# Where a modulation chunk is summed, and when its columns are taken, in a two-block transformer kernel

## The chip, the cores and the metric

One core of one Trainium2 chip runs the whole kernel. The metric is the device time of one execution in microseconds (us). The kernel before takes 2673.34 us (median of three runs, 2670.78 to 2675.28). The engines are TensorE (PE, matmuls; its weight loads are listed as PEld), VectorE (DVE), ScalarE (ACT), GpSimd (POOL) and SyncE (SP), which issues most DMAs.

## The reference, cut to what matters

The reference is a block of two transformer layers of width 1024 on 256 tokens, then a second block (a long convolution, a recurrent scan, a mixture of 16 experts). Everything is float32. What the change touches is the modulation: for each layer a vector of 6 x 1024 numbers is computed from the condition `c`, and shifts, scales and gates the layer.

```python
cond = jax.nn.silu(c)
for l in range(DEPTH):                       # DEPTH = 2
    mod = (cond @ ada_w[l] + ada_b[l])[:, None, :]
    shift_m, scale_m, gate_m, shift_f, scale_f, gate_f = jnp.split(mod, 6, axis=-1)
    h = rms_norm(x, norm_mix_g[l]) * (1.0 + scale_m) + shift_m
    ...                                      # projections, two attentions, gates
    x = x + gate_m * y                       # y: the output projection (w_out)
    h = rms_norm(x, norm_mlp_g[l]) * (1.0 + scale_f) + shift_f
    x = x + gate_f * (jnp.square(jax.nn.relu(h @ w_mlp_up[l])) @ w_mlp_down[l])
```

The second block has a modulation of the same kind, with weights `mod_w`.

## The kernel before, in words

The weights don't fit on the chip. The host lays each matrix out as chunks of (mostly) 2 MB, and SP loads them in one order, that of `weight_chunks` (L217), into a ring of four slots. Chunk n goes into the slot of chunk n-4. SP waits for the last job that lists chunk n-4 and only then issues the DMA (L2176); a chunk behind it in the order is issued after it. `Jobs` (from L341) holds the order of all PE jobs; a job is one PSUM bank (of eight) that PE fills and DVE or ACT empties, and `add(key, engine, chunks)` says which chunks it is the last to use.

A modulation vector is computed in chunks of 512 columns: 12 chunks for each of the modulations ("ada", 0), ("ada", 1) and ("mod", 0). Chunks come in three ways.

- On PE (`modulations`): four narrow matmuls side by side, then a second product. This is not changed.
- At places of layer 0 that `SUMMED_AT` and `COLUMNS_AT` list (L194, L196): DVE multiplies the chunk's weights by the condition and adds up the eight blocks of rows (`sums`, L2439: one tensor_scalar and seven scalar_tensor_tensor, 128x512 each), which leaves a 128x512 tile in SBUF. PE then adds up the 128 partitions and turns the row into columns (`summed_columns`, L2798): four matmuls with the tile's 128 columns as weights and a column of ones as the moving operand. DVE adds the bias (`biases`, L2461).
- Beside the MLP of both layers (`mlp_modulations`, L210): the same, with the chunks of the next modulation. In layer 0, chunks 2 to 8 of ("ada", 1) stand before the up chunks 0 to 6 (every second of 16 up steps), and chunks 0, 1 and 9 at the down steps 1, 3 and 5. In layer 1, chunks 4 to 8 of ("mod", 0) stand at the down steps 0 to 4.

The columns of a chunk are the last job that lists it, so they decide when its slot is free. An up step is 16 matmuls of 128x256 (32 records in the trace, two for each float32 matmul); a down step is 32 (64 records). PE runs the columns job of a step right after the step's matmuls. DVE runs, in a step, first the sums of that step, then the step's eviction, then the bias of the columns.

Order inside layer 0 (a: modulation chunk, d: down chunk): ... a8, up 6, up 7, d0, a0, d1, d2, a1, d3, d4, a9, d5, d6, d7. In layer 1 (m: chunk of the second block's modulation): ... up 7, m4, d0, m5, d1, m6, d2, m7, d3, m8, d4, d5, d6, d7.

In the head stage (L2610 on DVE, L2914 on PE) head h's scores, gates and the transposes of head h-1's weights follow each other on PE. DVE takes row maxima, forms the weights of head h-1, then the sums of that place, then every second head a norm (L2603), then the bias. The sums of chunk 11 of ("ada", 0) stand at head 7, their columns at place 8.

Of the kernel before, what the change touches and what calls it, by code (L numbers as in the profile page):

```python
# [13 lines left out]
P = 128  # L14
# [172 lines left out]
def side_modulations(l, turn):  # L187
# [4 lines left out]


SUMMED_AT = {("va", 0): ("ada", 0, 4), ("va", 1): ("ada", 0, 5), ("vb", 0): ("ada", 0, 6),  # L194
             0: ("ada", 0, 7), 1: ("ada", 0, 8), 3: ("ada", 0, 9), 5: ("ada", 0, 10), 7: ("ada", 0, 11)}
COLUMNS_AT = {("va", 1, 1): ("ada", 0, 4), ("vb", 0, 1): ("ada", 0, 5), ("vb", 1, 1): ("ada", 0, 6),  # L196
              1: ("ada", 0, 7), 2: ("ada", 0, 8), 4: ("ada", 0, 9), 6: ("ada", 0, 10), 8: ("ada", 0, 11)}


def summed_modulations(l, place):  # L200
# [9 lines left out]
def mlp_modulations(l, what, i):  # L210

    at = {0: {("up", 2 * n): 2 + n for n in range(7)} | {("down", 1): 0, ("down", 3): 1, ("down", 5): 9},
          1: {("down", n): 4 + n for n in range(5)}}[l]
    return [(*next_modulation(l), at[what, i])] if (what, i) in at else []


def weight_chunks():  # L217

    out = []

    def cols(name, array, l, c0, c1, rows=D, step=512):
        for n, c in enumerate(range(c0, c1, step)):
            out.append(((name, l, n), array, l, 0, rows, c, min(step, c1 - c)))

    def modulation_chunks(now):
        for name, nl, c in now:
            out.append(((name, nl, c), "ada_w" if name == "ada" else "mod_w_2", nl, 0, D, 512 * c, 512))

    def side(l, turn):
        modulation_chunks(side_modulations(l, turn))  # L230

    for c in ADA_ORDER:
        out.append((("ada", 0, c), "ada_w", 0, 0, D, 512 * c, 512))
    for l in range(DEPTH):
        side(l, MIX_NORM)
        cols("qk", "w_in", l, 0, 2048)
        cols("qkb", "w_in", l, 3072, 4608)
        for name, n, c0, c1 in (("va", 0, 2048, 2560), ("va", 1, 2560, 3072), ("vb", 0, 4608, 5120), ("vb", 1, 5120, 5376)):
            out.append(((name, l, n), "w_in", l, 0, D, c0, c1 - c0))
            modulation_chunks(summed_modulations(l, (name, n)))  # L240
        for turn in range(19):
            if turn < 8 and turn % 2 == 0:
                c = turn // 2
                out.append((("gates", l, c), "w_in", l, 0, D, 5376 + 512 * c, 512))
            if 10 <= turn < 18 and turn % 2 == 0:
                c = (turn - 10) // 2
                out.append((("wa", l, c), "w_branch_a", l, 0, D, 256 * c, 256))
            side(l, turn)
            modulation_chunks(summed_modulations(l, turn))
        out.append((("wb", l, 0), "w_branch_b", l, 0, 256, 0, D))  # L250
        cols("wo", "w_out", l, 0, D)
        side(l, MLP_NORM)
        for n in range(8):
            modulation_chunks(mlp_modulations(l, "up", 2 * n))
            out.append((("up", l, n), "w_mlp_up", l, 0, D, 512 * n, 512))
        for n in range(8):
            modulation_chunks(mlp_modulations(l, "down", n))
            out.append((("down", l, n), "w_mlp_down", l, 0, D_FF, 128 * n, 128))
    cols("hy", "w_in_2", 0, 0, 1536)
    cols("rw", "w_in_2", 0, 1536, 3328)  # L260
    out.insert(len(out) - 2, out.pop())
    out.extend((("hold", 0, k), None, 0, 0, 0, 0, 0) for k in range(4))
    cols("gates2", "w_in_2", 0, 3328, 5376)
    out.append((("hyp", 0, 0), "hy_proj_2", 0, 0, 512, 0, D))
    out.append((("rwp", 0, 0), "rw_proj_2", 0, 0, 512, 0, D))
    cols("wo2", "w_out_2", 0, 0, D)
    for e in range(N_EXP):
        for q in range(4):
            out.append((("w1", e, q), "exp_w1_2", e, 0, D, 512 * q, 512))
            out.append((("w3", e, q), "exp_w3_2", e, 0, D, 512 * q, 512))  # L270
        for q in range(4):
            out.append((("w2", e, q), "exp_w2_2", e, 0, D_EXP, 256 * q, 256))
    return out
# [63 lines left out]
class Jobs:  # L337


    def __init__(self):  # L340
# [10 lines left out]
        for l in range(DEPTH):  # L351
# [50 lines left out]
                add(("branchB", l, j), "v", [("wb", l, 0)] if j == 7 else [])  # L402
            for i in range(4):
                add(("wo", l, i), "v", [("wo", l, i // 2)] if i % 2 else [])
            add(("norm", "mlp", l), "s")
            self.modulations(side_modulations(l, MLP_NORM))
            for i in range(16):
                add(("up", l, i), "v", [("up", l, i // 2)] if i % 2 else [])
                for key in mlp_modulations(l, "up", i):
                    add(key, "v", [key])  # L410
                if i == 0:
                    self.modulations([])
                for step in context_steps(l, i):
                    self.context(*step)
            for j in range(8):
                add(("down", l, j), "v", [("down", l, j)])
                for key in mlp_modulations(l, "down", j):
                    add(key, "v", [key])

    def add(self, key, engine, chunks=()):  # L420
# [199 lines left out]
def build(nc, t, out):  # L620
# [26 lines left out]
    with ExitStack() as ctx:  # L647
# [1750 lines left out]
        def _(dve):  # L2398
# [62 lines left out]
            def biases(now):  # L2461

                for key in now:
                    to, bias = mod_target(*key, 1)
                    b = filled(dve, key)
                    free(v.tensor_tensor(to, b[:, 0:4].rearrange("p (a b) -> p a b", b=1), bias, ALU.add), key)

            def context(what, n):
                if what == "cT":
# [65 lines left out]
            for l in range(DEPTH):  # L2535
# [129 lines left out]
                for j in range(8):  # L2665
                    b = filled(dve, ("branchB", l, j))
                    if j >= 4:
                        dve.wait_ge(mix_ready, 8 * l + j - 3)
                    free(v.tensor_tensor(ar(A_WORK + SEQ * (j % 4), SEQ), b[:, 0:SEQ], ar(A_GATES + SEQ * (8 + j), SEQ), ALU.mult),
                         ("branchB", l, j))  # L2670
                    emptied(dve, ("branchB", l, j))
                    dve.sem_inc(gated, 1)
                for i in range(4):
                    b = filled(dve, ("wo", l, i))
                    for j in (2 * i, 2 * i + 1):
                        last = v.scalar_tensor_tensor(out=xT[:, j], in0=b[:, SEQ * (j % 2):SEQ * (j % 2) + SEQ],
                                                      scalar=mods[l % 2][:, 16 + j, 0:1], in1=xT[:, j], op0=ALU.mult, op1=ALU.add)
                    free(last, ("wo", l, i))
                amplitude(1, "norm_mlp_g", 32, 11)
                norm("mlp", l, xT, lambda k: amp[:, 1, k:k + 1], hT[:, 0])  # L2680
                modulations(side_modulations(l, MLP_NORM))
                for i in range(16):
                    mlp_sums(l, "up", i)
                    b = filled(dve, ("up", l, i))

                    dve.wait_ge(relu_ready, 16 * l + i + 1)
                    r = ar(A_QK + 512 * i, 512)
                    free(v.tensor_tensor(r, r, b[:, :], ALU.mult), ("up", l, i))  # L2688
                    biases(mlp_modulations(l, "up", i))
                    if i == 0:  # L2690
                        modulations([])
                    for step in context_steps(l, i):
                        context(*step)
                for j in range(8):
                    mlp_sums(l, "down", j)
                    b = filled(dve, ("down", l, j))
                    free(v.scalar_tensor_tensor(out=xT[:, j], in0=b[:, 0:SEQ], scalar=mods[l % 2][:, 40 + j, 0:1], in1=xT[:, j],
                                                op0=ALU.mult, op1=ALU.add), ("down", l, j))
                    biases(mlp_modulations(l, "down", j))
            second_vector(dve, chain, free, norm)  # L2700


# [3 lines left out]
        def _(pe):  # L2706
# [91 lines left out]
            def summed_columns(now, row_of):  # L2798

                for key in now:  # L2800
                    summed[0] += 1
                    b = start(key)
                    pe.wait_ge(mod_summed, summed[0])
                    for j in range(4):
                        mm = product(b[:, j:j + 1], [(row_of(key)[:, j * P:(j + 1) * P], col("ones"))])
                    finish(mm)

            def mlp_columns(l, what, i):
                summed_columns(mlp_modulations(l, what, i), lambda key: sum_row(l, key[2]))

            def side_columns(l, place):
                summed_columns(column_modulations(l, place), mod_row)
# [59 lines left out]
            for l in range(DEPTH):  # L2872
# [147 lines left out]
                for i in range(4):  # L3020
                    w = chunk(("wo", l, i // 2))
                    b = start(("wo", l, i))
                    for j in range(2):
                        o = 2 * (i % 2) + j
                        for k in range(KT):
                            mm = nc.tensor.matmul(b[:, j * SEQ:(j + 1) * SEQ], w[:, k, o * P:(o + 1) * P],  # L3026
                                                  ar(A_QK, 8, SEQ)[:, k] if i or j else mixed(k), start=(k == 0), stop=(k == KT - 1))
                    finish(mm)
                mean_of_squares("mlp", l, range(2))
                norm("mlp", l)  # L3030
                modulations(side_modulations(l, MLP_NORM))
# [110 lines left out]
```

## Time and profile before

| | before |
|---|---|
| median of 3 runs | 2673.34 us (2670.78 to 2675.28) |
| the profiled execution | 2677.31 us, its span 2675.5 us |
| PE busy | 2406.3 us (90%) |
| DVE busy | 947.7 us (35%) |
| ACT busy | 510.9 us (19%) |
| granted TensorE clock, mean | 0.932 |
| HBM read | 664.11 MB, 249 GB/s over the span |

Times inside the trace count from the start of the span. A busy share is an average over stages with different limits: the first block (up to about 1232 us) is mostly PE, the experts at the end read weights at 428 GB/s. An idle time in square brackets stands before an instruction, with the engine that ended it.

### The profile page before, as it was taken

The numbers are of one execution on the slowest core, as the hardware profiler recorded it, in microseconds if no ns is written. First come the engines' busy times: TensorE is split into PE (matmuls) and PEld (weight loads), VectorE is DVE, ScalarE is ACT, GpSimd is POOL, SyncE is SP. The second block draws the span as 40 slices with busy tenths as digits, with TensorE's granted clock in tenths as the row PEclk, the third lists the DMA queues.
The fourth block names the chain that finished last, engine by engine and source line by source line (L and its number), as shares of the span: only waits on it lengthen the run. The fifth ranks groups of instructions, "written<-read, shape, count | busy, mean of one in ns | idle before, by whom it ended". The sixth has DMA issues, their size and how long they took to land.

```text
span 2675.5 us, 39261 instructions
## 1 busy us (share of the span) xinstructions
PE 2406.3 (90%) x16714; PEld 1739.6 (65%) x16714; DVE 947.7 (35%) x1712; ACT 510.9 (19%) x1072; POOL 147.0 (5%) x142
## 2 busy tenths in 40 slices
PE   8999889999999899999999999998777777777776
PEld 6858678888858678887788998754433333333333
DVE  3757634322734522331577752231111111111112
ACT  2116310001116311001144521111000000000002
POOL 1310010000310020000000000100000000000000
PEclk9999899999999999999998999989787888878788
DMA  8346357546331354373100014679999999999998
GB/s 335 146 186 238 123 197 271 218 195 252 144 151 67 138 227 177 130 291 138 48 1 2 3 65 170 265 301 427 427 428 429 428 429 429 428 429 429 428 429 355
DMA packets 48783, 667.06 MB, mean 249 GB/s; under 512 B 5530, under 2 KB 5573, under 8 KB 7568
## 3 DMA queue, kind: packets, MB, share of 16 engines
q1 hardware_dynamic: 46928, 657.81, 60.1%
q0 software_dynamic: 1728, 7.38, 0.8%
q8 instruction: 102, 1.67, 0.3%
q14 instruction: 25, 0.20, 0.0%
HBM read 664.11 MB, written 1.05 MB: 249 GB/s over the span
## 4 chain that ended last, share of the span: by engine, by line
PE 66%; DMA 27%; DVE 5%; ACT 2%; issue 1%; DVEq 0%; SPq 0%
PE bank L2754 29%; PE bank L2730 22%; DMA arena<-exp_w 15%; DMA ring<-exp_w 11%; PE bank L2738 6%; PE bank L3026 2%; PE bank L2974 2%; DVE arena L2450 1%; PE bank L2742 1%; PE bank L1992 1%; DVE hT L2606 1%; PE bank L1887 1%; ACT arena L2376 0%; PE bank L2994 0%; PE bank L2771 0%
## 5 line engine op out<-in xcount | busy, mean ns | idle before, releaser
L2754 PE MATMUL bank<-hT,ring 128*128 128x256 f32 x2880 | 637.9, 381 | 3.7 <-ACT hT L2251 2.7
L2754 PEld LDWEIGHTS bank<-hT,ring 128*128 128x128 f32 x2880 | 545.3, 190 | 99.2 <-issue 21.2
L2738 PE MATMUL bank<-ring,arena 128*32 128x256 f32 (+1 forms) x2944 | 307.2, 566 | 126.5 <-DMA ring<-exp_w 112.9
L2738 PEld LDWEIGHTS bank<-ring,arena 128*32 128x32 f32 x2944 | 105.3, 127 | 298.5 <-issue 192.2
L2738 PE MATMUL bank<-arena 128*32 128x512 f32 (+1 forms) x1072 | 160.4, 732 | 79.3 <-DMA arena<-exp_w 78.5
L2754 PE MATMUL bank<-arena,ring 128*128 128x256 f32 x1024 | 225.2, 382 | 1.5 <-DVE arena L2688 1.5
L2730 PEld LDWEIGHTS bank<-vec,arena 128*128 128x128 f32 x1344 | 178.7, 213 | 71.9 <-issue 71.0
L2730 PE MATMUL bank<-arena 64*128 64x128 f32 (+4 forms) x1156 | 212.7, 385 | 4.4 <-ACT arena L1037 1.9
L2754 PEld LDWEIGHTS bank<-arena,ring 128*128 128x128 f32 x1024 | 194.9, 191 | 28.4 <-DVE arena L2688 1.9
L1623 DVE COPY arena<-bank 128x512 f32<-128x512 f32 x64 | 44.3, 692 | 466.6 <-PE bank L2738 466.6
L2730 PE MATMUL bank<-vec,arena 128*128 128x32 f32 (+2 forms) x1344 | 182.5, 288 | 3.4 <-DVE arena L2450 3.4
L2730 PEld LDWEIGHTS bank<-arena 64*128 64x128 f32 (+1 forms) x1156 | 140.4, 199 | 64.5 <-issue 48.2
L2738 PEld LDWEIGHTS bank<-arena 128*32 128x32 f32 x1072 | 35.5, 124 | 171.0 <-issue 149.8
L2566 DVE RECIPROCAL arena<-arena 128x512 f32<-128x512 f32 x28 | 93.9, 3353 | 63.6 <-ACT arena L2305 63.6
L2730 PE MATMUL bank<-hT,ring 128*128 128x256 f32 (+2 forms) x480 | 98.2, 361 | 0.0
L2730 PE MATMUL bank<-ring,hT 128*128 128x512 f32 (+1 forms) x256 | 97.4, 540 | 0.0
L2450 DVE SCALAR_TENSOR_TENSOR arena<-ring,hT,arena 128x512 f32<-128x512 f32 x126 | 94.7, 752 | 4.5
L2730 PEld LDWEIGHTS bank<-hT,ring 128*128 128x128 f32 x480 | 81.0, 190 | 15.5 <-issue 6.5
L1197 ACT ACTIVATE arena<-bank 128x512 f32<-128x512 f32 x64 | 38.2, 597 | 274.7 <-PE bank L2738 274.7
L2730 PE MATMUL bank<-ring 64*64 64x64 f32 x2432 | 90.3, 222 | 0.0
L2730 PEld LDWEIGHTS bank<-ring 64*64 64x64 f32 x2432 | 85.5, 137 | 4.5 <-issue 1.8
L2688 DVE TENSOR_TENSOR arena<-arena,bank 128x512 f32<-128x512 f32 x32 | 22.0, 688 | 167.2 <-ACT arena L2386 167.2
(344 smaller groups left out, 2190.9 us busy)
## 6 DMA issues: line engine op xcount, KB each, us to landing
ring<-exp_w SPq DMA_DIRECT2D x124, 2048.0 KB, 25.9
arena<-exp_w SPq DMA_DIRECT2D x65, 2048.0 KB, 26.4
ring<-w_in SPq DMA_DIRECT2D x38, 2048.0 KB, 8.0
ring<-ada_w SPq DMA_DIRECT2D x24, 2048.0 KB, 7.9
ring<-w_mlp_up SPq DMA_DIRECT2D x16, 2048.0 KB, 8.1
ring<-w_mlp_down SPq DMA_DIRECT2D x16, 2048.0 KB, 7.9
ring<-mod_w SPq DMA_DIRECT2D x12, 2048.0 KB, 7.7
ring<-w_out SPq DMA_DIRECT2D x6, 2048.0 KB, 7.6
```

Source lines behind the costliest of these rows:

```text
L1197: done(sc.activation(raw_row(2 * q), b[:, :], ACT.Identity), ("up1", k0, q))
L1623: done(v.tensor_copy(raw_row(2 * q + 1), b[:, :]), ("up3", k0, q))
L1887: nc.tensor.matmul(banks[par][:, p * 64:(p + 1) * 64], score_of("AK", 2 * at[0] + par)[:, p], vt[:, p, pars[par]], start=(p == 0), stop=False)
L1992: mm = nc.tensor.matmul(b[:, j * SEQ:(j + 1) * SEQ], w[:, k, o * P:(o + 1) * P], ar(E_MIX, 8, SEQ)[:, k] if i or j else mixed(k), start=(k ...
L2450: ins = v.scalar_tensor_tensor(out=row, in0=w[:, k], scalar=of(k), in1=row, op0=ALU.mult, op1=ALU.add)
L2566: chain(v.reciprocal(rs, rs))
L2606: chain(v.reciprocal(root_oa, root_oa))
L2730: mm = nc.tensor.matmul(out_, a, b, start=(i == 0), stop=(i == len(pairs) - 1))
L2738: mm = nc.tensor.matmul(o, a, b, start=(start and i < 4), stop=(stop and i >= len(pairs) - 4))
L2754: mm = nc.tensor.matmul(b[:, i * SEQ:(i + 1) * SEQ], w[:, k, j * P:(j + 1) * P], rhs(k), start=(k == 0), stop=(k == count - 1))
L2974: mm = nc.tensor.matmul(banks[i][:, 0:SEQ], w[:, k, i * P:(i + 1) * P], ar(A_OA, 8, SEQ)[:, k], start=(k == 0), stop=(k == KT - 1))
L3026: mm = nc.tensor.matmul(b[:, j * SEQ:(j + 1) * SEQ], w[:, k, o * P:(o + 1) * P], ar(A_QK, 8, SEQ)[:, k] if i or j else mixed(k), start=(k ...
```

## The change

Three things. The sums of chunk 11 of ("ada", 0) move from head 7 to the start of the output projection ("wo"), its place in the order of the weights with them (behind the second branch's weights), and its columns from place 8 to the projection's step 1. The columns of the MLP's modulation chunks are taken one up or down step later; the sums and the order of the weights stay where they are. And the columns themselves are no longer made by matmuls with ones: PE transposes the four 128x128 blocks of the tile into a whole bank, and DVE adds up each block along its free axis (tensor_reduce) before the bias.

```diff
-             0: ("ada", 0, 7), 1: ("ada", 0, 8), 3: ("ada", 0, 9), 5: ("ada", 0, 10), 7: ("ada", 0, 11)}
+             0: ("ada", 0, 7), 1: ("ada", 0, 8), 3: ("ada", 0, 9), 5: ("ada", 0, 10), "wo": ("ada", 0, 11)}
...
-              1: ("ada", 0, 7), 2: ("ada", 0, 8), 4: ("ada", 0, 9), 6: ("ada", 0, 10), 8: ("ada", 0, 11)}
+              1: ("ada", 0, 7), 2: ("ada", 0, 8), 4: ("ada", 0, 9), 6: ("ada", 0, 10), ("wo", 1): ("ada", 0, 11)}
...
+def mlp_columns_at(l, what, i):
+
+    return mlp_modulations(l, what, i - 1)
...
         out.append((("wb", l, 0), "w_branch_b", l, 0, 256, 0, D))
+        modulation_chunks(summed_modulations(l, "wo"))
         cols("wo", "w_out", l, 0, D)
...
             for j in range(8):
                 add(("down", l, j), "v", [("down", l, j)])
-                for key in mlp_modulations(l, "down", j):
+                for key in mlp_columns_at(l, "down", j):
                     add(key, "v", [key])
...
                     b = filled(dve, key)
-                    free(v.tensor_tensor(to, b[:, 0:4].rearrange("p (a b) -> p a b", b=1), bias, ALU.add), key)
+                    columns_of = stat[:, 52:56]
+                    chain(v.tensor_reduce(columns_of, b[:, :].rearrange("p (a b) -> p a b", b=P), AX.X, ALU.add))
+                    free(v.tensor_tensor(to, columns_of.unsqueeze(2), bias, ALU.add), key)
+                    emptied(dve, key)
...
+                side_sums(l, "wo")
                 for i in range(4):
                     b = filled(dve, ("wo", l, i))
...
-                        mm = product(b[:, j:j + 1], [(row_of(key)[:, j * P:(j + 1) * P], col("ones"))])
+                        mm = turn(b[:, j * P:(j + 1) * P], row_of(key)[:, j * P:(j + 1) * P])
...
-                summed_columns(mlp_modulations(l, what, i), lambda key: sum_row(l, key[2]))
+                summed_columns(mlp_columns_at(l, what, i), lambda key: sum_row(l, key[2]))
```

The up steps of `Jobs`, the biases on DVE (`biases(mlp_columns_at(...))` in both loops) and the projection's step on all of `Jobs`, DVE and PE change in the same way.

## Rows read from the trace of the kernel before

**Rows 1.** The page: the chain that ended last, share of the span by engine.

```profile
PE 66%; DMA 27%; DVE 5%; ACT 2%; issue 1%; DVEq 0%; SPq 0%
```

**Rows 2.** Timeline of SP's queue, down steps of layer 1 (start, us, issue).

```profile
1131.84 0.33 SPq L2176 DMA_DIRECT2D ring<-mod_w  x1
1132.21 0.43 SPq L2176 DMA_DIRECT2D ring<-w_mlp_down  x1
...
1146.54 0.33 SPq L2176 DMA_DIRECT2D ring<-mod_w  x1
1146.92 0.43 SPq L2176 DMA_DIRECT2D ring<-w_mlp_down  x1
```

**Rows 3.** DMA issues at 1132.21 and 1146.92: count, size, us to landing.

```profile
ring<-w_mlp_down SPq DMA_DIRECT2D x1, 2048.0 KB, 13.1
...
ring<-w_mlp_down SPq DMA_DIRECT2D x1, 2048.0 KB, 12.2
```

**Rows 4.** SP's queue, down steps of layer 0; the landing of the issue at 586.8.

```profile
544.35 0.81 SPq L2176 DMA_DIRECT2D ring<-w_mlp_down  x2
...
572.87 14.25 SPq L2176 DMA_DIRECT2D ring<-w_mlp_down  x3
...
ring<-w_mlp_down SPq DMA_DIRECT2D x1, 2048.0 KB, 7.7
```

**Rows 5.** Timeline of PE: down steps of layer 0, then of layer 1.

```profile
544.18 27.87 PE L2754 MATMUL bank<-arena,ring 128*128 128x256 f32 x128
...
1130.86 0.95 PE L2730 MATMUL bank<-vec,arena 128*128 128x1 f32 x8
...
1131.67 14.06 PE L2754 MATMUL bank<-arena,ring 128*128 128x256 f32 x64
...
1146.38 14.06 PE L2754 MATMUL bank<-arena,ring 128*128 128x256 f32 x64
```

**Rows 6.** Timeline of PE: up steps of layer 1, transposes between pairs.

```profile
1009.08 1.04 PE L2742 MATMUL bank<-cst,arena 128*128 128x128 f32 x8
...
1023.76 1.04 PE L2742 MATMUL bank<-cst,arena 128*128 128x128 f32 x8
```

**Rows 7.** Timeline of PE: columns in the up steps of layer 0.

```profile
414.73 1.02 PE L2730 MATMUL bank<-vec,arena 128*128 128x1 f32 x8 [0.57 <-DVE arena L2450]
...
430.24 1.02 PE L2730 MATMUL bank<-vec,arena 128*128 128x1 f32 x8 [0.57 <-DVE arena L2450]
```

**Rows 8.** Timeline, end of the head stage: layer 0, then layer 1.

```profile
275.22 0.63 PE L2742 MATMUL bank<-cst,arena 128*128 128x128 f32 x4 [1.26 <-DVE arena L2598]
275.50 5.47 DVE L2450 SCALAR_TENSOR_TENSOR arena<-ring,hT,arena 128x512 f32<-128x512 f32 x7
...
282.39 2.04 PE L2730 MATMUL bank<-hT,cst 128*128 128x512 f32 x2 [4.81 <-ACT hT L2329]
...
294.05 1.12 PE L2730 MATMUL bank<-hT,cst 128*128 128x512 f32 x2
...
872.18 0.63 PE L2742 MATMUL bank<-cst,arena 128*128 128x128 f32 x4 [1.02 <-DVE arena L2598]
...
885.17 1.13 PE L2730 MATMUL bank<-hT,cst 128*128 128x512 f32 x2
```

**Rows 9.** Timeline of DVE: row maxima at head 5; around the output projection's start.

```profile
249.61 1.28 DVE L2615 TENSOR_REDUCE stat<-bank 128x2 f32<-128x512 f32 x2
...
353.80 0.42 DVE L2669 TENSOR_TENSOR arena<-bank,arena 128x256 f32<-128x256 f32 x1 [0.44 <-PE bank L2730]
...
360.70 0.87 DVE L2676 SCALAR_TENSOR_TENSOR xT<-bank,mod,xT 128x256 f32<-128x256 f32 x2 [6.49 <-PE bank L3026]
```

**Rows 10.** Busy by engine, PEclk, DMA share, GB/s in one stretch; then timeline of PE.

```profile
288.00:292.00 4.00, 4.00 (x12) 2.72 (x13) 1.91 (x4) 0.00 (x0) 0.00 (x0) 0.50 0.51 213
...
390.49 7.17 PE L2754 MATMUL bank<-hT,ring 128*128 128x256 f32 x32 [2.71 <-ACT hT L2251]
...
1115.28 15.75 PE L2754 MATMUL bank<-arena,ring 128*128 128x256 f32 x64
```

More of the change, by code:

```diff
@@ L404, in __init__ @@
                 add(("wo", l, i), "v", [("wo", l, i // 2)] if i % 2 else [])
+                self.columns(l, ("wo", i))
             add(("norm", "mlp", l), "s")
@@ L408, in __init__ @@
                 add(("up", l, i), "v", [("up", l, i // 2)] if i % 2 else [])
-                for key in mlp_modulations(l, "up", i):
+                for key in mlp_columns_at(l, "up", i):
                     add(key, "v", [key])
@@ L2678, in _ @@
                     free(last, ("wo", l, i))
+                    biases(column_modulations(l, ("wo", i)))
                 amplitude(1, "norm_mlp_g", 32, 11)
@@ L2688, in _ @@
                     free(v.tensor_tensor(r, r, b[:, :], ALU.mult), ("up", l, i))
-                    biases(mlp_modulations(l, "up", i))
+                    biases(mlp_columns_at(l, "up", i))
                     if i == 0:
@@ L2698, in _ @@
                                                 op0=ALU.mult, op1=ALU.add), ("down", l, j))
-                    biases(mlp_modulations(l, "down", j))
+                    biases(mlp_columns_at(l, "down", j))
             second_vector(dve, chain, free, norm)
@@ L3028, in _ @@
                     finish(mm)
+                    side_columns(l, ("wo", i))
                 mean_of_squares("mlp", l, range(2))
```

## The prediction

> **What bounds the kernel now.** I read the chain that ended last first: TensorE (PE) holds 66% of it and DMA 27% [rows 1]. The DMA share is the experts' weights at the end, which this change doesn't touch; it starts when the second block releases it and slides with whatever comes before. So the change is worth what it is worth on PE in the first block. Then I read the timelines of the stages that the diff names, then SP's queue beside PE in the same stages, since every 2 MB chunk of weights goes through SP in one fixed order into a ring of four slots.
>
> The view of SP shows two things. In the MLP's second half of layer 1, SP issues modulation chunk 6 at 1131.84 and down chunk 2 at 1132.21, right when the columns job of chunk 4 ends; 14.70 us later the same for 7 and 3 [rows 2]. A chunk n waits until the last job that lists chunk n-4 has ended, and behind a waiting issue all later ones wait. And the landing times: a chunk issued alone lands 7.7 us after its issue [rows 4], one issued right behind another 12.2 to 13.1 [rows 3]. A down step of layer 1 lasts 14.71 us from start to start [rows 5]. So before, both chunks land just inside the step that hides them. There is no slack for one more step.
>
> **The change, part by part.**
>
> *Columns by four transposes.* From 27.87 us for 128 matmul records and 14.06 for 64, 64 records cost 13.81; the period of 14.71 leaves 0.90 for a columns job of eight one-column records [rows 5]. Two up steps of layer 1 with eight transposes between them last 14.68 [rows 6], so eight cost 0.87 and four 0.44. Each job gets 0.46 shorter on PE. VectorE (DVE) pays instead: a 128x512 reduction out of PSUM, 0.64 by the pair that takes 1.28 [rows 9], and its hand-over; I take 0.7.
> - Three jobs among the value projections: -1.4 (DVE has nothing queued there that PE waits for).
> - Eight jobs in the down steps, 3 in layer 0 and 5 in layer 1: -3.7. The extra 0.7 on DVE lies beside 13.81 of matmuls.
> - Heads 1 and 2: -0.9. At heads 4 and 6 the bias add stands directly before the row maxima of the next head [rows 9], and PE then waits for that head's weights. There PE's gain is swallowed and 0.7 is added each time: +1.4. Bounds from below and above: -0.9 and +1.4.
>
> *Columns a step later in the up stage of layer 0.* Today PE waits 0.57 for DVE's sums before the columns, and the period of two steps is 15.51 [rows 7]. A step later the sums (some 6 us) are long done: 13.81 + 0.44 = 14.25, so -1.26 six times, and -0.46 the first time, where nothing waits: -8.0. What becomes late next: modulation chunk and up chunk of two pairs on are now issued together at the end of a pair, and the up chunk lands 0.54 + 12.2 to 13.1 later, against 14.25 of cover. It fits with 0.6 to 1.5 us to spare. I cost it at nothing; above, 1 us six times.
>
> *Sums of chunk 11 moved from head 7 to the output projection.* In layer 0 these sums (from 275.50) stand in front of head 7's weights, and PE idles 4.81 until 282.39. From the transposes of head 6 (275.22) to the last mean of the head stage (294.05) are 18.83 us. Layer 1 does the same with no sums and no columns: 872.18 to 885.17, 12.99 [rows 8]. So -5.8. At the new place DVE is free from 354.2 (its last eviction) to 360.70, and needs 6.0 [rows 9]; PE asks for the columns one projection step after that. The columns job adds +0.4 to PE. The ring: with this chunk gone from its place the branch weights come earlier, and the next layer's chunk 11 is issued after the projection's second step instead of before the first; it still has over 10 us. Bounds -6.5 and -3.
>
> Sum so far: -1.4 - 3.7 - 0.9 + 1.4 - 8.0 - 5.8 + 0.4 = **-18.0**.
>
> *Columns a step later in the down stages.* Here the release of the slot moves too: the columns job is the last job of its chunk, though only DVE's sums read it. The order in layer 1 is m4 d0 m5 d1 m6 d2 m7 d3 m8 d4 d5 d6 d7 (m: modulation, d: down). m6 waits for the columns of m4, which now run after down step 1. d2's slot is free by then, but d2 stands behind m6 in SP's queue. So d2 is issued when PE is about to start it. The same holds for m7 and d3, m8 and d4: three times an issue 0.54 after PE would have started (1146.92 against 1146.38 [rows 2, 5]) and a landing 12.2 after that: 12.7 each, 38.2. d5 takes the slot of m7, whose columns now run after down step 4: issued alone, 0.2 + 7.7 = 7.9. d6 and d7 come right behind it or a step ahead, and land in time. In layer 0 the order is a0 d1 d2 a1 d3 d4 a9 d5 d6 d7. d3 and d5 take the slots of a0 and a1, whose columns jobs let them go at 544.35 and 572.87 today, one step before they are needed [rows 4]. A step later is exactly when they are needed: 7.9 twice. The next layer's first chunks queue behind each other at the end, but the last of them lands about when it does today. Sum: 38.2 + 3 x 7.9 = **+61.9**; with every landing 0.9 later (13.1 for 12.2), +67.3. DVE is not behind it: its sums need 6 us, and PE asks for them a step later.
>
> *The clock after a stall.* After the 4.81 us of idling TensorE was granted 0.50, the lower of 1.2 and 2.4 GHz, and still had it at 288 to 292 while it worked. The down step at 1115.28, after a stretch of sparse one-column matmuls, took 15.75 where others took 14.06: 1.7 lost. After 2.71 idle at 390.49 nothing was lost [rows 10]. The new stalls are six, of 8 to 13 us. Bounds: 0, and 10 us at half speed, so 5 each (30). I take 1.7, since that row is a down step too: **+10.2**.
>
> The Trainium skill's page "TensorE: Matmul & The Clock Gate", section "Why this matters for your kernels", asks to keep idle gaps out from between bursts of matmuls, since the engine falls back to half its clock after one. It speaks against this change; by it all six restarts run slow, by the row at 390.49 alone none would, and the sum moves by 10.
>
> In all -18.0 + 61.9 + 10.2 = +54.1. The profiled execution took 2677.31, 4.0 above the median of the three runs (2673.34): 2731.4 by its own time, 2727 as a median.
>
> **Rivals.**
> 1. *No stall, only the gains: faster.* If the ring had slack that I miss, so that every chunk were there one step later too, -18 stands alone: 2655. For it: PE waits for no weights in these stages today. Against: SP issues 0.03 after the columns job ends (1130.86 + 0.95 [rows 5], 1131.84 [rows 2]), and 12.7 can't hide in the 0.5 that is left. It decides from the point where the landing would take under half a microsecond.
> 2. *Only the chunk that takes the slot itself comes late* (SP not holding d2, d3, d4 back): three stalls of 7.9, with 5 for the clock, less 18: +11, 2684. Against: 1131.84 and 1132.21 are one release and two issues in order.
> 3. *The clock stays low through each restart, and the up chunks of layer 0 just miss:* +30 for +10, and 6: 2753.
> 4. *The gain at head 7 is taken back* by another wait there, such as the late row maxima: 5.8 less, 2733. For it: PE already idles 1.26 before 275.22 for the same DVE chain [rows 8]. Against: layer 1 runs that chain without the sums and shows what is left.
>
> **How the numbers follow.** The forecast, with rival 4, has 0.82; rival 3 0.09; rival 1 0.04; rival 2 0.05. The likeliest is 2727. Low end: no loss by the clock and gains of 20: 2715, less a little for half of rival 2: 2712. High end: landings 0.9 later, gains of 14 and half of rival 3's clock: 2755. Two runs within 0.2% (5 us) can't be told apart; only a mix of rivals 1 and 2 gives that: 0.02. Faster 0.04, slower 0.94.
>
> **What would show it.** In the down stage of layer 1 PE waits for the down chunk (DMA) three times about 12.7 and once 7.9, in layer 0 twice 7.9; SP issues the modulation and down chunk right behind the columns of one step later; the granted clock is 0.50 after each of the waits. The up stage of layer 0 has a period near 14.25 and no wait for L2450. Between heads 6 and the band scores PE idles under 2 us at a time. The prediction is wrong if the down steps of layer 1 follow each other in under 15 us, if a wait for up chunks appears in every pair, or if the six waits are there and the sum comes out under 2700 all the same.

## The result, and the profile after

The changed kernel takes 2735.61 us (median of 4 runs, 2733.68 to 2737.72). Against the kernel before (2672.94, the three runs given at the start and a fourth), the ratio is 1.0233 [1.0219, 1.0247]: 2.3% slower. The forecast was 2727, in a range from 2712 to 2755.

| | before | after |
|---|---|---|
| the profiled execution | 2677.31 us | 2734.45 us, its span 2732.6 us |
| PE busy | 2406.3 us (90%) | 2412.4 us (88%) |
| granted TensorE clock, mean | 0.932 | 0.920 |

PE is busy 6 us longer, with 92 instructions fewer; the other 51 of the 57 us between the two executions is idle time. The list of what PE waits for (total us, times, longest) has one large entry that the kernel before doesn't have, and one that has grown by more than 1 us (it was 3.9 in 5 waits):

```profile
PE bank L2766 <- DMA ring<-w_mlp_down: 61.3, 6, 12.7
...
PE bank L2754 <- DVE arena L2608: 6.7, 6, 2.5
```

The timeline of PE in the down stage of layer 1 shows four of the six waits (start, us, instruction, in brackets the idle time before it and what ended it). L2766 is the down matmul, L2754 the transposes:

```profile
1122.23 30.13 PE L2766 MATMUL bank<-arena,ring 128*128 128x256 f32 x128
1152.20 0.60 PE L2754 MATMUL bank<-cst,arena 128*128 128x128 f32 x4
1165.45 16.90 PE L2766 MATMUL bank<-arena,ring 128*128 128x256 f32 x64 [12.64 <-DMA ring<-w_mlp_down]
...
1195.52 15.54 PE L2766 MATMUL bank<-arena,ring 128*128 128x256 f32 x64 [12.72 <-DMA ring<-w_mlp_down]
...
1224.12 16.58 PE L2766 MATMUL bank<-arena,ring 128*128 128x256 f32 x64 [12.63 <-DMA ring<-w_mlp_down]
...
1248.83 16.18 PE L2766 MATMUL bank<-arena,ring 128*128 128x256 f32 x64 [7.69 <-DMA ring<-w_mlp_down]
1264.85 0.60 PE L2754 MATMUL bank<-cst,arena 128*128 128x128 f32 x4
1265.29 27.79 PE L2766 MATMUL bank<-arena,ring 128*128 128x256 f32 x128
```

Steps followed each other every 14.71 us before [rows 5]; here it is 30.07 (1165.45 to 1195.52). And each step behind a wait takes 15.5 to 16.9 where it took 14.06. SP's queue in the same stretch, to be laid beside [rows 2]:

```profile
1152.84 0.33 SPq L2183 DMA_DIRECT2D ring<-mod_w  x1
1153.21 0.43 SPq L2183 DMA_DIRECT2D ring<-w_mlp_down  x1
...
1182.82 0.33 SPq L2183 DMA_DIRECT2D ring<-mod_w  x1
1183.19 0.43 SPq L2183 DMA_DIRECT2D ring<-w_mlp_down  x1
```

The transposes of chunk 4 end near 1152.8, SP wakes at 1152.84, issues modulation chunk 6 and 0.37 later down chunk 2, and PE has nothing to do until that lands, 12.2 after its issue. The pair is the same as before, only one step later, when there is no step left to hide it.

In layer 0 two down chunks come late, each behind a release of its own slot:

```profile
550.31 29.39 PE L2766 MATMUL bank<-arena,ring 128*128 128x256 f32 x128 [7.53 <-DMA ring<-w_mlp_down]
...
588.18 30.93 PE L2766 MATMUL bank<-arena,ring 128*128 128x256 f32 x128 [8.04 <-DMA ring<-w_mlp_down]
```

The parts that were to gain did. The up stage of layer 0, against [rows 7]: no wait for the sums, and a period of 14.26 (427.73 to 441.99) for 15.51.

```profile
427.73 0.60 PE L2754 MATMUL bank<-cst,arena 128*128 128x128 f32 x4
428.17 13.98 PE L2766 MATMUL bank<-hT,ring 128*128 128x256 f32 x64
441.99 0.60 PE L2754 MATMUL bank<-cst,arena 128*128 128x128 f32 x4
```

The end of the head stage, against [rows 8]: 12.98 us from the first to the last of these lines, for 18.83 before and 12.99 in layer 1.

```profile
274.85 0.63 PE L2754 MATMUL bank<-cst,arena 128*128 128x128 f32 x4 [2.52 <-DVE arena L2608]
275.32 1.89 PE L2742 MATMUL bank<-arena 128*128 128x256 f32 x8
278.75 1.10 PE L2742 MATMUL bank<-hT,cst 128*128 128x512 f32 x2 [1.54 <-ACT hT L2336]
...
287.83 1.12 PE L2742 MATMUL bank<-hT,cst 128*128 128x512 f32 x2
```

The chain by engine hardly differs from [rows 1]. Its second line, the same chain by line of the kernel, names the waits: the sixth entry is 2% of the span.

```profile
PE 67%; DMA 28%; DVE 3%; ACT 1%; issue 1%; SPq 0%; DVEq 0%
PE bank L2766 31%; PE bank L2742 21%; DMA arena<-exp_w 17%; DMA ring<-exp_w 7%; PE bank L2750 6%; DMA ring<-w_mlp_down 2%; PE bank L3038 2%; PE bank L2986 2%; PE bank L2754 2%; PE bank L1999 1%; DVE hT L2616 1%; PE bank L1894 1%; ACT arena L2383 0%; PE bank L3006 0%; PE bank L2783 0%
```

A table by stage shows gains and losses side by side. It is worked out from PE's timelines: each cell is how much longer (+) a stage takes in one profiled execution than in that of the kernel before, from its first matmul to that of the next stage. The stages begin with the span, at the first up step of layer 0, its first down step, the first projection of layer 1, its first down step, and the second block's first projection; the last cell reaches to PE's last matmul.

| kernel | to up 0 | up 0 | down 0 | layer 1 to its down | down 1 | block 2 | all |
|---|---|---|---|---|---|---|---|
| after | -7.2 | -7.8 | +20.0 | +1.9 | +54.0 | -3.8 | +57.1 |
| down_back (e1) | -9.7 | -7.8 | -1.0 | +4.6 | -1.8 | -0.9 | -16.5 |
| release_by_sums (e2) | -7.1 | -8.0 | -1.3 | -3.1 | -2.3 | -3.3 | -25.0 |
| down_first (e3) | -7.3 | -7.9 | -1.1 | -1.3 | -4.0 | -5.2 | -26.7 |
| kept_busy (e4) | -5.5 | -8.0 | +16.4 | -1.3 | +42.3 | -5.1 | +38.7 |
| transposes_alone (e5) | -3.6 | -3.3 | -1.1 | +4.8 | -1.7 | -1.0 | -6.0 |
| sums_at_wo_alone (e6) | -6.4 | +1.7 | -0.3 | -3.9 | 0.0 | -4.7 | -13.7 |
| down_late_alone (e7) | -0.3 | +5.1 | +21.0 | -3.9 | +54.7 | 0.0 | +76.5 |
| up_late_alone (e8) | +1.4 | -3.2 | 0.0 | -1.3 | +0.6 | -3.5 | -5.9 |
| release_and_ones (e9) | -11.3 | -8.0 | +0.5 | -0.9 | -2.3 | -1.4 | -23.5 |
| ones_down_first (e10) | -9.3 | -8.0 | -1.2 | -0.8 | -3.9 | +0.3 | -22.9 |
| release_again (e11) | -9.7 | -8.0 | -1.3 | +4.7 | -1.6 | -1.1 | -17.0 |

Two of the stages contain nothing that the change does ("layer 1 to its down", "block 2"), and differ by up to 5 us all the same. That is what single executions scatter by, and why whole times are compared by their medians below.

### The profile page after: what moved, and what is told of

Read it like the earlier page. It is cut to its first block, busy times and chain, and to the rows that moved or that the text cites. A ratio compares the mean times of both kernels' runs of the same rounds, so it can differ in the third digit from the quotient of the medians.

```text
span 2732.6 us, 39112 instructions
## 1 busy us (share of the span) xinstructions
PE 2412.4 (88%) x16622; PEld 1738.7 (64%) x16622; DVE 963.2 (35%) x1735; ACT 510.9 (19%) x1072; POOL 147.1 (5%) x142
## 4 chain that ended last, share of the span: by engine, by line
PE 67%; DMA 28%; DVE 3%; ACT 1%; issue 1%; SPq 0%; DVEq 0%
PE bank L2766 31%; PE bank L2742 21%; DMA arena<-exp_w 17%; DMA ring<-exp_w 7%; PE bank L2750 6%; DMA ring<-w_mlp_down 2%; PE bank L3038 2%; PE bank L2986 2%; PE bank L2754 2%; PE bank L1999 1%; DVE hT L2616 1%; PE bank L1894 1%; ACT arena L2383 0%; PE bank L3006 0%; PE bank L2783 0%
## 5 line engine op out<-in xcount | busy, mean ns | idle before, releaser
L2766 PE MATMUL bank<-hT,ring 128*128 128x256 f32 x2880 | 639.4, 382 | 2.3 <-DMA ring<-w_mlp_up 1.3
L2766 PEld LDWEIGHTS bank<-hT,ring 128*128 128x128 f32 x2880 | 546.4, 191 | 98.4 <-issue 21.2
L2766 PE MATMUL bank<-arena,ring 128*128 128x256 f32 x1024 | 239.1, 398 | 62.7 <-DMA ring<-w_mlp_down 61.3
L2766 PEld LDWEIGHTS bank<-arena,ring 128*128 128x128 f32 x1024 | 205.0, 201 | 95.0 <-DMA ring<-w_mlp_down 62.7
L2742 PEld LDWEIGHTS bank<-vec,arena 128*128 128x128 f32 x1160 | 157.0, 218 | 62.6 <-issue 62.3
L2742 PE MATMUL bank<-vec,arena 128*128 128x32 f32 (+2 forms) x1160 | 162.3, 297 | 0.0
L2742 PEld LDWEIGHTS bank<-hT,ring 128*128 128x128 f32 x480 | 81.0, 190 | 15.5 <-issue 6.5
L2252 ACT ACTIVATE arena<-xT 128x512 f32<-128x512 f32 x16 | 10.1, 630 | 377.9 <-DVE xT L2709 305.6
## 6 DMA issues: line engine op xcount, KB each, us to landing
ring<-w_mlp_down SPq DMA_DIRECT2D x16, 2048.0 KB, 12.2
```

The source lines that it names most:

```text
L2742: mm = nc.tensor.matmul(out_, a, b, start=(i == 0), stop=(i == len(pairs) - 1))
L2766: mm = nc.tensor.matmul(b[:, i * SEQ:(i + 1) * SEQ], w[:, k, j * P:(j + 1) * P], rhs(k), start=(k == 0), stop=(k == count - 1))
```

## The experiments

Theory A is that of the prediction: the columns job lets the slot go, a step later is a step too late, and SP's fixed order makes the next chunk late as well. The first three kernels undo only that, each in another way, and keep all the rest of the change. Every group of kernels ran beside the kernel before, whose medians there (2672.94 to 2674.82) lie within 2 us of each other.

**The columns of the down stages back in their step (e1).**

```diff
 def mlp_columns_at(l, what, i):
-    return mlp_modulations(l, what, i - 1)
+    return mlp_modulations(l, what, i - 1 if what == "up" else i)
```

> The changed kernel with the columns of the down steps taken in their own step again; the up steps, the transposes and the sums at the output projection stay as changed. Theory A (the late columns jobs free the slots late, and SP's fixed order makes PE wait for down chunks): the six waits (61.3 us in the profile of the changed kernel) and the slow restarts behind them (13.5) go; 2735.6 - 74.8 = 2661, between 2655 and 2666, faster than the kernel before by 7 to 18. Theory B (the transposes and VectorE's reductions in the down steps cost the time): they stay, so over 2700.

2655.06 us (2652.01 to 2660.81), ratio to before 0.9924 [0.9907, 0.994], and no wait for a down chunk. So the whole loss is in the down stages' shift, and the rest of the change is worth 19 us by the medians beside it (2674.28 before; 16 to 25 by the ratio), where the prediction had 18.

**The slot let go by DVE's sums (e2).** The columns stay a step late. SP waits for the sums of the chunk, which are the last to read it; this holds for every chunk that DVE sums, not only those of the down stages:

```diff
-                if m is not None:
+                if m is not None and chunks[m][0] in summed_no:
+                    sp.wait_ge(mod_summed, summed_no[chunks[m][0]])
+                elif m is not None:
```

> The changed kernel, but SP releases the slot of a summed modulation chunk when VectorE's sums have read it, not when the columns job ends; the columns stay a step later. Theory A, sharpened (what hurts is only when the slot is let go, not when the columns are taken): no wait for a down chunk in the MLP, 2655 to 2663, equal to the run with the down columns back to 4 us. Rival (a late columns job itself costs, through banks or VectorE's order): the waits go, but 10 us or more stay over that run.

2652.11 us (2651.66 to 2655.09; 3 below the expected range), ratio 0.992 [0.9903, 0.9936], no wait for a down chunk. SP's queue and PE in its down stage of layer 1:

```profile
1102.04 0.33 SPq L2190 DMA_DIRECT2D ring<-mod_w  x1
1111.54 0.33 SPq L2190 DMA_DIRECT2D ring<-w_mlp_down  x1
1117.97 0.33 SPq L2190 DMA_DIRECT2D ring<-mod_w  x1
```

```profile
1095.76 29.56 PE L2773 MATMUL bank<-arena,ring 128*128 128x256 f32 x128
1125.16 0.60 PE L2761 MATMUL bank<-cst,arena 128*128 128x128 f32 x4
1125.60 13.98 PE L2773 MATMUL bank<-arena,ring 128*128 128x256 f32 x64
```

Modulation chunk 6 is issued when the sums of chunk 4 end (1102.04), 23 us ahead of the columns at 1125.16. The late columns as such cost nothing; that they are the job that frees the slot is what costs.

**The down chunk issued ahead of the modulation chunk (e3).** Columns and releases stay as in the changed kernel; the two lines of the order change places:

```diff
         for n in range(8):
-            modulation_chunks(mlp_modulations(l, "down", n))
             out.append((("down", l, n), "w_mlp_down", l, 0, D_FF, 128 * n, 128))
+            modulation_chunks(mlp_modulations(l, "down", n))
```

> The changed kernel with the down chunk ahead of the modulation chunk of the same step in the order of the weights, nothing else. Theory A (SP holds the down chunk behind the modulation chunk): d2, d3, d4 of layer 1 take the slots of d0, d1, d2 and stand behind no modulation chunk that is released late, and no down chunk takes a slot that is let go in the step before it is needed: no waits, 2655 to 2663. Rival (only sharing a slot with a modulation chunk hurts, the order of issue doesn't): the three waits of 12.7 in layer 1 shrink to some 8 at most instead of going, 2680 to 2690.

2660.31 us (2650.61 to 2662.38), ratio 0.995 [0.9933, 0.9966], no wait for a down chunk. SP's queue:

```profile
1111.81 0.33 SPq L2183 DMA_DIRECT2D ring<-w_mlp_down  x1
1126.06 0.33 SPq L2183 DMA_DIRECT2D ring<-mod_w  x1
1126.43 0.43 SPq L2183 DMA_DIRECT2D ring<-w_mlp_down  x1
```

The modulation chunk waits as long as in the changed kernel (1126.06 is the end of the columns after down step 1), and a down chunk still stands behind it. But that is now down chunk 3, which PE starts at 1140.12, a step later; chunk 2 went out at 1111.81. The lateness is the same and it causes no wait, which confirms that the three long waits came from who stood behind the waiting issue. The three short ones, each of a chunk behind the release of its own slot, go for another reason: in this order no down chunk takes a slot that is let go only in the step before. The median is 5 to 8 above those of e1 and e2; the trace kept is that of the fastest of the four runs and can't show why. e10 below, with the same order, takes 2653.46.

**PE kept busy in the waits (e4).** Matmuls without use run into the bank of the next down step until shortly before its chunk lands; nothing else changes.

```diff
+                    keep_busy(start(("down", l, j)), {(0, 3): 8, (0, 5): 8, (1, 2): 14, (1, 3): 14, (1, 4): 14, (1, 5): 8}.get((l, j), 0))
```

> The changed kernel; PE runs 8 or 14 idle products of 128x512 into the next bank ahead of each of the six waits for a down chunk, some 7 and 12 us, so that it is not idle while it waits. Theory A with the clock: the waits stay (the weights land when they land), the down steps behind them go back from 15.5 to 16.9 us to 14.06: 2735.6 - 13.5 = 2722, between 2717 and 2727. Rival (those steps are slow for another reason, such as the landing of the next chunks in the same SBUF): they stay slow, 2733 to 2738.

2717.61 us (2716.05 to 2718.98), ratio 1.0163 [1.0146, 1.018]: 18.0 less than the changed kernel, for 13.5 expected. The timeline of PE (L2759 are the matmuls without use):

```profile
1144.97 12.18 PE L2759 MATMUL bank<-cst 128*128 128x512 f32 x28
1157.76 14.08 PE L2766 MATMUL bank<-arena,ring 128*128 128x256 f32 x64 [0.60 <-DMA ring<-w_mlp_down]
...
1172.11 12.18 PE L2759 MATMUL bank<-cst 128*128 128x512 f32 x28
1184.57 14.08 PE L2766 MATMUL bank<-arena,ring 128*128 128x256 f32 x64 [0.28 <-DMA ring<-w_mlp_down]
```

The chunk still lands 12.8 and 12.5 after the columns of the step before have ended, but the step behind it takes 14.08 again (and 27.89 for two, in layer 0; so it is behind all six waits). So the slow steps are the clock after an idle engine, and not a late part of the chunk or a busy memory. In the stage table the two down stages are 15.3 shorter than after's: the 13.5, and 2.26 that the changed kernel lost in its first two down steps (30.13 for 27.87 here). That second part is not the edit's: without it these two steps take 29.56 in e2 and 27.87 in e3. Against both stands a wait for the next weights that is 0.7 longer. The other 3 us lie in stages that the edit doesn't touch, and in the scatter.

The other half of the question is whether the parts add up. Four kernels have one part of the change each, on the kernel before (2673.43 us, median of 29 runs beside them).

**The transposes alone (e5).**

```diff
-                        mm = product(b[:, j:j + 1], [(row_of(key)[:, j * P:(j + 1) * P], col("ones"))])
+                        mm = turn(b[:, j * P:(j + 1) * P], row_of(key)[:, j * P:(j + 1) * P])
```

with the change's `tensor_reduce` in `biases`.

> The kernel before with one part of the change: the columns by four transposes, added up by VectorE; nothing is moved. Theory A (TensorE sets the pace, VectorE's 0.7 us of reduction lies beside it except at heads 4 and 6): 0.46 us less on TensorE in three jobs among the value projections (-1.4), in seven of the up steps (-3.2), in eight of the down steps (-3.7), at heads 1 and 2 (-0.9), and +1.4 at heads 4 and 6: -7.8, so 2666 by 2673.5. Rival B (VectorE's reduction takes the place of the matmuls wherever somebody waits for it): within 2 us of the kernel before. No wait for a down chunk under either.

2667.75 us (2660.5 to 2671.34, 12 runs), ratio 0.9966 [0.9951, 0.9982], that is 5 to 13 us less; A's 7.8 lies inside, and B's 2 doesn't. By stage, -3.3 in the up steps (3.2 expected), -1.1 and -1.7 in the down steps (1.4 and 2.3). At head 6 PE now waits 2.53 for VectorE's weights, 1.26 before [rows 8]:

```profile
274.74 0.63 PE L2745 MATMUL bank<-cst,arena 128*128 128x128 f32 x4 [2.53 <-DVE arena L2601]
```

**The sums of chunk 11 at the projection alone (e6).**

```diff
-             0: ("ada", 0, 7), 1: ("ada", 0, 8), 3: ("ada", 0, 9), 5: ("ada", 0, 10), 7: ("ada", 0, 11)}
+             0: ("ada", 0, 7), 1: ("ada", 0, 8), 3: ("ada", 0, 9), 5: ("ada", 0, 10), "wo": ("ada", 0, 11)}
```

and the columns of it at ("wo", 1), as in the change.

> The kernel before with one part: the sums of modulation chunk 11 and its columns (still by matmuls with ones) moved from heads 7 and 8 to the output projection. Theory A: the head stage of layer 0 ends 5.8 us earlier and the projection gets 0.9 longer: -4.9, so 2668.5. In the trace the stretch from the transposes of head 6 to the last mean is near 13 us in place of 18.83. Rival B (another wait takes that place, or the branch weights come late): between -2 and +1, with the new wait in the list of waits.

2669.1 us (2661.05 to 2674.25, 12 runs), ratio 0.9982 [0.9968, 0.9997]. That is 1 to 9 us less: 4.9 lies inside, but so does the edge of B's range, since the effect is as small as the scatter. The trace settles it for the head stage: 12.99 us between these two lines (18.83 before).

```profile
275.40 0.63 PE L2746 MATMUL bank<-cst,arena 128*128 128x128 f32 x4 [1.27 <-DVE arena L2600]
...
288.39 1.13 PE L2734 MATMUL bank<-hT,cst 128*128 128x512 f32 x2
```

**The down stages' columns a step later, alone (e7).** The edit of e1 with "down" in place of "up", columns by matmuls with ones.

> The kernel before with one part: the columns of the modulation chunks one step later in the down stages only (still by matmuls with ones). Theory A (the whole loss is this part, by the order of SP's queue): six waits for down chunks, three near 12.7 us and three near 7.8, together 61 to 62, and some 13 us more in the slow steps right behind them: +75, so 2748 (2742 to 2755), which is more than the whole change costs. Rival B (the loss needs another part too, such as the earlier chunk 11 or the columns moved in the up stage): under 2715, with fewer waits.

2751.92 us (2744.6 to 2754.15, 4 runs), ratio 1.028 [1.0252, 1.0309]: 67 to 83 us more, 75 expected. Six waits again:

```profile
PE bank L2759 <- DMA ring<-w_mlp_down: 60.5, 6, 12.7
```

By stage the two down stages are 75.7 longer. This part needs no other part of the change to do its harm.

**The up stage's columns a step later, alone (e8).** The same function with "up".

> The kernel before with one part: the columns one step later in the up stage of layer 0 only (still by matmuls with ones). Theory A (the up chunks have slack enough in the ring): the period of two up steps goes from 15.51 to the 14.71 of steps with eight one-column records, six times: -4.8, so 2669, and no wait for an up chunk. Rival B (the up chunk issued behind the modulation chunk lands late, as in the down stage): a wait for it in every pair, 0 to 1.5 us each, and the time is that of the kernel before or up to 6 us above.

2666.49 us (2664.56 to 2674.17, 12 runs), ratio 0.9974 [0.9961, 0.9988]: 3 to 10 us less, 4.8 expected. The period is 14.71 and none of the columns waits, nor any up step of layer 0 after the first:

```profile
409.29 0.95 PE L2735 MATMUL bank<-vec,arena 128*128 128x1 f32 x8
410.10 14.06 PE L2759 MATMUL bank<-hT,ring 128*128 128x256 f32 x64
423.99 0.95 PE L2735 MATMUL bank<-vec,arena 128*128 128x1 f32 x8
```

By medians the four parts give -5.7, -4.3, +78.5 and -6.9, in all +61.5; the whole change, +62.7. They add up, with intervals of 4 to 8 us to either side of each; an interaction between them of some 10 us wouldn't show.

**Can it be made better than both?** The release by sums already beats the kernel before. What is left of the change's own costs are the two longer waits at heads 4 and 6. e9 takes their columns by matmuls with ones again, on top of e2; e10 issues the down chunk first, on top of e9; e11 is e2 once more.

```diff
+                        mm = product(b[:, j:j + 1], [(row, col("ones"))]) if key in BY_ONES else turn(b[:, j * P:(j + 1) * P], row)
```

> The changed kernel with its slots let go by VectorE's sums, and the columns at heads 4 and 6 taken by matmuls with ones again. Theory A (VectorE's reduction stands ahead of the next head's row maxima there, and TensorE waits 1.3 us longer each time): the two waits go back from 1.5 and 2.5 us to 0.3 and 1.3, the columns cost 0.46 more each: -1.6, so 2651 where the release alone gave 2652. Rival B (VectorE's time there is made up by the next wait anyway): no difference or up to 1 us longer, and the waits of the head stage sum up to the same.

> The kernel with the slots let go by the sums and the columns of heads 4 and 6 by ones, and in each down step the down chunk issued ahead of the modulation chunk too. Theory A (each of the two orders alone already takes away all the waits): nothing more to gain, 2651 (2649 to 2655), no wait for a down chunk. Rival B (the modulation chunk comes late behind the down chunk, and the sums with it): a wait for the sums (TensorE on VectorE) in the down steps, 1 to 5 us in all.

> The changed kernel with its slots let go by VectorE's sums, once more, beside the two others on the same chip. Both theories: 2652 (2650 to 2656), no wait for a down chunk; it is the measure for what the columns by ones at heads 4 and 6 give.

Medians of 6 runs each: 2654.02 (ratio 0.992 [0.9899, 0.9941]), 2653.46 (0.992 [0.9904, 0.9936]) and 2654.24 (0.9919 [0.9903, 0.9935]). All three beat the kernel before by 0.8%, and none beats another. The waits of e9 did go back; here is PE at head 6 of e9, then of e11:

```profile
273.24 0.63 PE L2766 MATMUL bank<-cst,arena 128*128 128x128 f32 x4 [1.27 <-DVE arena L2620]
```

```profile
274.67 0.63 PE L2761 MATMUL bank<-cst,arena 128*128 128x128 f32 x4 [2.53 <-DVE arena L2615]
```

Up to the first up step, e9's execution is 1.7 ahead of e11's and e10's 2.2 ahead of e2's, for 1.6 expected (in the first pair the granted clock at the end of the head stage is 1.00, in the second it falls to near 0.50; see the last section), but that can't be seen in whole times that spread over 8 to 17 us. e10 showed no wait for the sums in the down steps, so its rival fell.

## Why the prediction was right, and where it was short

- *Down stages, the stalls.* Right in place, number and size: three of 12.7 (12.64, 12.72, 12.63) and three of 7.9 (7.69, 7.53, 8.04), 61.3 in all for 61.9. e3 shows the mechanism, e2 its root, and rival 1 is excluded by the six waits. Rival 2 said that SP would not hold d2, d3 and d4 back: the three long waits speak against it. The Trainium skill's page "DMA: Bandwidth & Descriptors", section "Anatomy of one DMA — SWDGE (gpsimd) path", says that a semaphore wait is done by the issuing sequencer before it dispatches. That section is on GpSimd's path and these DMAs are SP's; the trace agrees, with SP's two issues 0.37 apart after one release.
- *The clock after a stall.* This term was too small: 10.2 forecast, 13.5 measured as the slow steps' excess over 14.06 and 27.87 (2.84, 1.48, 2.52 and 2.12 in layer 1, 1.52 and 3.06 in layer 0). I had taken 1.7 from one down step that followed sparse matmuls; behind a real idle stretch the mean is 2.25. All six restarts were slow, so the bound from the restart at 390.49 with no loss [rows 10] was the wrong row. Rival 3's 5 each did not come either; the clock was back before the step was over, as these windows behind two of the waits show (after the busy times of the five engines: granted clock, DMA share, GB/s):

```profile
1165.00:1169.00 4.00, 3.55 (x8) 2.83 (x9) 1.57 (x3) 0.00 (x0) 0.00 (x0) 0.50 0.00 0
1169.00:1173.00 4.00, 4.00 (x15) 3.30 (x14) 0.00 (x0) 0.00 (x0) 0.00 (x0) 0.73 0.00 0
...
1195.00:1199.00 4.00, 3.48 (x9) 2.89 (x10) 1.62 (x3) 0.00 (x0) 0.00 (x0) 0.56 0.00 0
1199.00:1203.00 4.00, 4.00 (x20) 3.51 (x19) 0.00 (x0) 0.00 (x0) 0.00 (x0) 1.00 0.00 0
```

  The rule that the prediction weighed, from the Trainium skill's page "TensorE: Matmul & The Clock Gate" (no idle gaps between bursts of matmuls), holds here behind all six waits, and e4 puts a price on it. The Trainium skill says on the same page, section "What's actually happening", that the number of slow matmuls at a kernel's start differs from run to run; the spread from 1.48 to 3.06 over six restarts of one execution is of the same kind.
- *What no term had.* The two down stages are 74.0 longer in the profile. Stalls, slow steps and 3.7 less for the columns make 71.1. Of the other 2.9, the four transposes in front of a wait take 0.60 and not 0.44, since nothing overlaps their end (0.16 six times, 1.0); the first two down steps of layer 1 lost 2.26 by the clock, where before the first lost 1.7 (0.6); and the first projection of layer 1 waits 0.90 for its weights, 0.24 before (0.7). The rest is under 1 us.
- *The up stage.* -8.0 forecast, -7.8 measured, with a period of 14.25. The up chunks do land in time. The 0.6 to 1.5 us of slack that I gave them held.
- *Sums at the projection.* -5.8 and +0.4 forecast; e6 and the profile after show 5.84, and 0.44 of transposes that nothing waits for at the projection. Rival 4 (another wait takes the gain back) is excluded: the head stage has come down to layer 1's 12.99. In part the size was luck, since 12.99 is not what is left at the full clock: the kernel before, layer 1 and the changed kernel all ran the end of that stretch at a granted 0.50, and e1, e9 and e11, which kept 1.00, take 11.33 from line to line. In the wait before the first up step 1.4 more were gained, which is not this part's. PE waited 1.34 there for the up chunk, and 2.71 before. [rows 10] names ScalarE for the 2.71, but the chunk, issued at 381.42, landed 9.0 later, just before PE started at 390.49; in the changed kernel it landed 7.7 after its issue, and PE started before ScalarE was done (384.60). In e5, which moves nothing, it landed after 7.8, and PE waited 1.47.
- *Heads 4 and 6.* +1.4 forecast. The wait grows by 1.26 each time, 0.46 of which is PE being earlier: +1.6, which e9 gave back.
- *In all.* Between the two profiled executions 54.1 were forecast and 57.1 came. The down stages, forecast with 68.4 (61.9 + 10.2 - 3.7), took 74.0, 5.6 more; the stages ahead of them gained 15.0 for 14.3; layer 1 and the second block, where nothing was forecast, gave +1.9 and -3.8. The medians lie 62.7 apart, since the profiled execution of before was 4.4 above the median of its four runs and that of after 1.2 below. Of the 8.6 by which the median passed the forecast, 3.3 are the clock term, 2.3 the small terms above, and the rest is this scatter. By medians the columns' shift in the down stages costs 80.6 (after against e1) or 78.5 (e7), where 72.1 was forecast (61.9 + 10.2); by the traces of the two down stages it is near 77 and 75.7.
- *The range.* 2712 follows from its terms; 2755 does not. Landings 0.9 later (67.3), gains of 14 and half of rival 3's clock (15) above 2673.3 make 2742; 2755 takes nearly all of rival 3's 30. The measured 2735.61 lies below both.

## What to carry to other kernels

A job that is moved carries its releases with it: ask of every job whether it is the last to use a buffer, and whether the loads behind that release have a step to spare. In a queue that issues in order, the price of a late release is set by the transfer that stands behind the waiting one, so let the slot go where its data is last read, or put the transfer that is due first in front. And a stall of 8 to 13 us on TensorE costs more than its length: count 2 us more for the step behind it (1.5 to 3.1 in these six).

## What the runs showed of the hardware

The idle time before a burst doesn't settle by itself what the clock does. In the kernel before, the first up step of layer 0 followed 2.71 us of idling and lost nothing [rows 10]. In e7 the same step followed 2.47 us, and it and the next lost 4.7 us together (8.86 for 7.17, 17.10 for 14.06; in e8 the step alone lost 1.7, after 2.53 us). PE in e7:

```profile
390.19 8.86 PE L2759 MATMUL bank<-hT,ring 128*128 128x256 f32 x32 [2.47 <-DMA ring<-w_mlp_up]
...
401.80 17.10 PE L2759 MATMUL bank<-hT,ring 128*128 128x256 f32 x64
```

The windows of e7 over these steps show two falls of the granted clock, the second while PE ran 24 records of one-column matmuls (398.88 to 401.80) without a gap; before, the same stretch was granted 1.00 throughout. In e6 the step behind these 24 lost 1.7 (15.75 for 14.06), with no loss in the step ahead of them. These are the +5.1 and +1.7 of "up 0" in the table.

```profile
390.00:394.00 4.00, 3.81 (x11) 3.07 (x12) 3.82 (x6) 1.35 (x4) 0.00 (x0) 0.61 1.00 426
394.00:400.00 6.00, 6.00 (x34) 5.40 (x32) 1.89 (x4) 0.60 (x1) 0.00 (x0) 0.97 0.65 276
400.00:410.00 10.00, 10.00 (x39) 8.51 (x39) 0.87 (x4) 0.00 (x0) 0.00 (x0) 0.66 0.55 210
```

Nor does the kernel settle it. e2 and e11 are the same kernel, and at the end of the head stage PE idled alike in both (2.5, 1.5, 0.3 and 0.8 us between its bursts). One execution fell to a granted clock of 0.50 (282 to 286), the other stayed at 1.00. These are the same 20 matmul records in e2, then in e11:

```profile
282.00 5.88 PE L2749 MATMUL bank<-arena 128*128 128x256 f32 x20 [0.78 <-ACT arena L2373]
```

```profile
281.40 3.46 PE L2749 MATMUL bank<-arena 128*128 128x256 f32 x20 [0.78 <-ACT arena L2373]
```

Up to the first up step this makes 2.6 us between them, which is the difference between -7.1 and -9.7 in the table.

A transfer of 1 MB on GpSimd's queue, issued while SP's queue is loading chunks (`ctx`, in layer 1), landed after 11.2 us in the kernel before and after 17.2 in e1 and e11 (17.3 in e5; 14.7 in e2, which is e11's kernel). In e1, e5 and e11 PE waits for it and then runs its next matmuls slowly. That is most of the +5 in "layer 1 to its down", and it is in no part of the change: the changed kernel's landed after 13.1, without a wait. PE in e1:

```profile
991.56 1.97 PE L2754 MATMUL bank<-cst,arena 128*128 128x128 f32 x8 [3.84 <-DMA arena<-ctx]
```

What decides between 11 and 17 us was not tried.
